# A chunked scan's decay completion moves from the state's part of a step to the output's, and the state gets a bank of its own

### Which function is being tuned?

```python
def ssd_scan(x, dt, a, bm, cm, h0):       # 16 heads x 64, 2 groups, state 128, chunks of 128 tokens
    acum = jnp.cumsum(dt * a.reshape(SSM_GROUPS, hg), axis=2)
    diff = acum[:, :, :, None] - acum[:, :, None, :]
    decay = jnp.exp(jnp.where(causal, diff, -jnp.inf))
    xdt = x * dt[..., None]
    cb = jnp.einsum('bclgn,bcsgn->bclsg', cm, bm)
    y_diag = jnp.einsum('bclsg,bclsgk,bcsgkp->bclgkp', cb, decay, xdt)
    to_end = jnp.exp(acum[:, :, -1:] - acum)
    chunk_states = jnp.einsum('bclgn,bclgk,bclgkp->bcgkpn', bm, to_end, xdt)
    chunk_decay = jnp.exp(acum[:, :, -1])
    def step(h, inp):
        s_c, d_c = inp
        return h * d_c[..., None, None] + s_c, h
    h_final, h_prev = lax.scan(step, h_init, (chunk_states, chunk_decay))
    y_off = jnp.einsum('bclgn,bcgkpn,bclgk->bclgkp', cm, h_prev, jnp.exp(acum))
    return y_diag + y_off, h_final
```

### Which lines change?

On TensorE `lift` of the next chunk goes from the end of the `state` part to the start of the `out` part; on ScalarE `exponents` goes the same way; on VectorE `out` comes ahead of the next chunk's `products`. In the first group the state is written to bank 3, no longer to bank 7, and the other units of that phase turn through banks 0 to 2. Both phases have the new order; the second group keeps bank 7 for both.

```diff
+    THREE = (0, 1, 2)
# TensorE
         def state(n):
             pe.wait_ge(*D.at("ssd", n, "xdtE"))
-            b = take((7,), ("psn", n), (D, ("ssd", n, "hT")))
+            b = take((3,) if n < 16 else (7,), ("psn", n), (D, ("ssd", n, "hT")))
...
         def memory_rows(kind, n, mt):
-            b = take(PROJ, (kind, n, mt), (A, ("mem", kind, n, mt)), (D, ("mem", kind, n, mt)))
+            b = take(THREE, (kind, n, mt), (A, ("mem", kind, n, mt)), (D, ("mem", kind, n, mt)))
...
         def keys_to_columns(n):
-            b = take(PROJ, ("kT", n), (A, ("mem", "kT", n)))
+            b = take(THREE, ("kT", n), (A, ("mem", "kT", n)))
# TensorE, third phase (the fourth likewise)
             elif it[0] == "state":
                 state(it[1])
+            elif it[0] == "out":
                 lift(it[1] + 1)
-            elif it[0] == "out":
                 out(it[1])
...
             else:
-                project(*it)
+                project(*it, banks=THREE)
# VectorE, third phase (the fourth likewise)
             elif it[0] == "out":
+                out(it[1])
                 products(it[1] + 1)
-                out(it[1])
# ScalarE, third phase (the fourth likewise)
             elif it[0] == "state":
+                state(it[1] + 1)
+            elif it[0] == "out":
                 exponents(it[1] + 1)
-                state(it[1] + 1)
```

More of the change, by code:

```diff
@@ L1968, in scalar_program @@
                 if it[1] < 31:
+                    state(it[1] + 1)
+            elif it[0] == "out":
+                if it[1] < 31:
                     exponents(it[1] + 1)
-                    state(it[1] + 1)
             elif it[0] == "exp":
```

### What does the profiler show before the change?

One profiled execution on the slowest core, in us unless ns is written; L12 is line 12 of the kernel. 1 busy time (PEld: TensorE's weight loads), 2 busy tenths in 40 slices (PEclk: granted clock), 3 DMA queues, 4 the chain that ended last, 5 costly groups with the idle time before them and its releaser, 6 DMA issues.

```text
span 1131.7 us, 18583 instructions; the slowest of 8 cores (1120.4 to 1131.7 us)
## 1 busy us (share of the span) xinstructions
PE 943.0 (83%) x6589; PEld 494.0 (44%) x6696; DVE 568.3 (50%) x968; ACT 533.1 (47%) x876; POOL 149.6 (13%) x177
## 2 busy tenths in 40 slices
PE   2798997978888788988776998899996879687997
PEld 1344453455444344444442443455553344343443
DVE  3589986055565354544577676235532523242332
ACT  3477774364554666665675521555551122213211
POOL 5000010011001000000000124010112023223210
PEclk9889998988999689997886999899998789897999
DMA  9922107249211010303010104954378868878731
GB/s 179 192 62 59 65 6 89 30 76 134 36 19 20 0 20 1 39 1 38 1 19 1 39 19 64 133 81 70 57 113 161 174 168 205 204 176 195 208 120 65
DMA packets 99671, 94.52 MB, mean 84 GB/s; under 512 B 6002, under 2 KB 80018, under 8 KB 99580
## 3 DMA queue, kind: packets, MB, share of 16 engines
q0 software_dynamic: 52928, 43.10, 28.6%
q1 hardware_dynamic: 46652, 50.22, 14.9%
HBM read 116.16 MB, written 20.24 MB: 121 GB/s over the span
## 4 chain that ended last, share of the span: by engine, by line
PE 55%; DVE 11%; DMA 11%; ACT 10%; issue 10%; SPq 1%; POOL 1%; DVEq 0%; ACTq 0%; POOLq 0%
PE pp L710 23%; PE pp L1080 11%; PE pp L978 5%; DVE mix L1278 3%; DMA hn<-w_out 3%; DMA o_ssm_s<-ar 3%; DMA ar<-st_ssm 2%; PE pp L837 2%; DMA mix<-x_p 2%; PE pp L833 2%; ACT ar L1937 1%; ACT ar L1885 1%; PE pp L1004 1%; PE pp L849 1%; PE pp L911 1%
## 5 line engine op out<-in xcount | busy, mean ns | idle before, releaser
L710 PE MATMUL pp<-hn,ring 128*128 128x512 bf16 (+1 forms) x1710 | 356.4, 360 | 16.5 <-ACT mix L1810 7.8
L710 PEld LDWEIGHTS pp<-hn,ring 128*128 128x128 bf16 x1760 | 154.8, 101 | 188.6 <-issue 40.9
L1278 DVE SCALAR_TENSOR_TENSOR mix<-pp,ar,mix 128x509 f32<-128x509 f32 (+1 forms) x144 | 97.4, 737 | 21.8 <-ACT mix L1754 21.4
L1080 PE MATMUL pp<-hn,mix 128*128 128x512 bf16 (+1 forms) x413 | 96.1, 381 | 0.4
L1611 DVE TENSOR_TENSOR ar<-pp,ar 128x512 f32<-128x512 f32 (+1 forms) x34 | 23.2, 690 | 140.3 <-PE pp L1080 137.4
L561 POOL TENSOR_TENSOR ar<-ar 128x1 f32<-128x1 f32 (+1 forms) x53 | 39.8, 751 | 389.3 <-DVE ar L1618 151.3
L1080 PE MATMUL pp<-ring,mix 128*128 128x512 bf16 (+1 forms) x281 | 76.6, 420 | 1.9 <-issue 1.0
L554 POOL DMA_DIRECT2D ring<-w_in x27 | 24.5, 910 | 325.5 <-PE pp L710 248.8
L2067 ACT CAST ar<-ar 128x512 bf16<-128x512 f32 x32 | 19.6, 618 | 99.7 <-DMA ar<-st_ssm 99.7
L1080 PEld LDWEIGHTS pp<-hn,mix 128*128 128x128 bf16 (+1 forms) x420 | 41.8, 100 | 50.8 <-issue 2.9
L978 PE MATMUL pp<-ring,hn 128*128 128x512 bf16 (+1 forms) x272 | 60.0, 380 | 0.5 <-ACT mix L1959 0.5
(11 more groups left out here) (300 smaller groups left out, 1611.7 us busy)
## 6 DMA issues: line engine op xcount, KB each, us to landing
ring<-w_in POOLq DMA_DIRECT2D x27, 512.0 KB, 9.4
mix<-x_p SPq DMA_DIRECT2D x16, 512.0 KB, 6.6
ar<-ck POOLq DMA_DIRECT2D x16, 512.0 KB, 5.9
ar<-x_p SPq DMA_DIRECT2D x16, 512.0 KB, 7.2
ar<-cv POOLq DMA_DIRECT2D x16, 512.0 KB, 8.2
ar<-st_ssm SPq DMA_DIRECT2D x32, 256.0 KB, 6.5
y_p<-ar SPq DMA_DIRECT2D x16, 512.0 KB, 4.6
o_ssm_s<-ar SPq DMA_DIRECT2D x32, 256.0 KB, 5.2
```

What stands on the lines that cost most here:

```text
L710: ins = e.matmul(bank(b)[:, 0:n], w[:, k, (c % 2) * 128:(c % 2) * 128 + 128], hnT[:, k, lo:lo + n], start=k == 0, stop=k == 7)
L1080: ins = e.matmul(bank(b)[:L], mixT[:, k, i * 128:i * 128 + L], wout(k)[:, half * 512:(half + 1) * 512], start=k == 0, stop=k == 23)
L1278: e.scalar_tensor_tensor(to, row[:, 0:509 + kk] if q == 0 else row[:, kk:kk + 509], cwc[:, c, 1 + kk:2 + kk], to, ALU.mult, ALU.add).then_ ...
```

### What were the times without the change?

| | before |
|---|---|
| time, median of 3 | 1140.61 us (1133.45 to 1142.29) |
| the profiled execution's own time | 1133.25 us |
| its span, slowest core | 1131.7 us |
| busy: TensorE, VectorE, ScalarE, GpSimd | 943.0, 568.3, 533.1, 149.6 us |
| granted TensorE clock, mean of that core | 0.916 |
| chain that ended last | TensorE 55%, VectorE 11%, DMA 11%, ScalarE 10%, issue 10% |

### Did it help?

The edit cost 1.6% of the run time.

The change made the kernel slower: 1156.39 us (median of 4 runs, 1153.98 to 1160.53) against 1139.86 us before, a ratio of 1.0158 with a 95% interval of 1.0104 to 1.0211. Forecast were 1122 us and a range of 1105 to 1136 us.

What follows compares the result with a forecast made beforehand. TensorE was taken to bound the kernel, with gaps waiting for ScalarE or VectorE. Gains of 15 us in the third phase and 4 us in the fourth, 19 us off 1140.6, gave 1122 us; range 1105 to 1136 us.

Steps and rivals of the forecast that it cites:

- the one on the banks: Third phase: three banks are enough for projections, at one eviction of 0.60 us per 1.89 us of matmuls; no cost counted.
- The counter-case that was named: Fourth phase: late second exponential delays VectorE's products and attention, 22 us over 15 steps, giving 1148 us; slower had chance 0.06.
- The sum for the third phase: Third phase: 13.3 us and 4.9 us of TensorE waits removed, 3 us given back, a gain of 15 us.
- the two terms: Third phase: moving the completion removes 13.3 us of first-exponential waits; the state's own bank removes 4.9 us of bank 7 waits.
- The sum for the fourth phase: Fourth phase: 4 us gained of 12.4 us of first-exponential waits, none of 11.8 us for bank 7, which stays shared.

### Why was the prediction wrong?

**The main cause** is a side effect of the banks and not the move of the completion. The third phase's other units were taken off the ring of banks 0 to 3. That ring is used again in the fourth phase, for the gates' projections in groups of four, and how far it had been turned decides with which bank each group begins: with bank 2 before the change, with bank 0 after it. Banks 0 and 1 hold attention's scores, which ScalarE's exponential has to read first. Six groups of gate projections stand behind attention's work, and each came to wait for that exponential: 16.3 us in all on core 0, where the row was 0.3 us before. Starting the ring at bank 0 in the kernel before, with nothing else changed, made it 2.4% slower (1161.76 us against 1133.58 us beside it); starting it at bank 2 in the changed kernel made that one 1.1% faster than before (1122.46 us against 1136.66 us beside it).

**The step that failed** is the one on the banks. The forecast asked whether three banks are enough for the projections of the third phase, at one eviction of 0.60 us per 1.89 us of matmuls, and put at nothing what taking these units off the ring of four does to the ring's later users. The first half holds: the third phase became shorter, and no row of a wait for an eviction came up there. The second half cost 26 us: the fourth phase was counted 4 us shorter and came out 26 us longer on core 0 (262.2 to 288.3 us), and 26 to 35 us longer on the eight cores. The ring's counter runs on through the program, so taking users away in one phase shifts the banks of all later users. It could have been read from the program: 30 units on the ring in the third phase, 30 mod 4 is 2, scores on banks 0 and 1.

**The wait's own sum is not all of it.** TensorE's waits in the fourth phase add up to 53.4 us before and 75.9 us with the change on core 7, and to 53.5 and 76.0 us on core 2: 22.5 us more on both, of which some 16 to 17 us are the new wait. The rest of the growth is time in which TensorE is busy, in the same matmuls: 4 us more on core 7, whose phase grew by 26 us at a granted clock of 0.84 before and after, and 10 us more on core 2, the slowest, whose phase grew by 33 us at a clock of 0.81 in place of 0.84. With the ring put back the clock of the phase is 0.87 to 0.89 on the eight cores, and with only the ring's start changed it is 0.83 to 0.84, against 0.84 to 0.87 before. No run moves the clock alone, so how much of the loss it carries stays open.

**The counter-case that was named** had a time near the measured one (1148 us) and the wrong mechanism: the second exponential behind other work on ScalarE, VectorE held up at the products, attention late, at 1.5 us a step. The changed profile could be taken for that, since ScalarE and VectorE do wait more in the fourth phase. But VectorE's wait of the products for the second exponential, the first link of that chain, did not grow. In the fourth phase on core 0, first before (365 to 626 us), then with the change (352 to 639 us):

```profile
DVE ar L1410 <- ACT ar L1889: 1.2, 1, 1.2
```

```profile
DVE ar L1411 <- ACT ar L1890: 1.1, 4, 0.3
```

And with the ring at bank 2, the new order in the fourth phase and the old one give ratios to before of 0.9892 and 0.9887, which can't be told apart. What looked like an effect of the order on three engines was TensorE standing before an occupied bank. Whether the new order adds a few us where the ring starts at bank 0 stays open (1.0158 with it, 1.0090 with the old, and the intervals just overlap).

**The sum for the third phase held in kind and was some us too high.** Forecast were 15 us: 13.3 us of waits for the first exponential and 4.9 us of waits for the shared bank taken away, and 3 us given back because the next rows wait for the later second exponential. On core 0 the first wait went from 13.3 to 5.8 us and not to nothing: 3.2 us of it stand before the first step, outside the loop that the change reorders. The 4.9 us are gone, and the wait for the second exponential grew by 2.9 us, as forecast. That is 9.5 us, and the phase is 10 us shorter, the step behind it 1.5 us. With the fourth phase put back as before, the kernel is 1.13% faster, about 13 us (6 to 20).

**That the two terms can be added** is not what the runs show. The order alone, with the state still in the shared bank, shortened the third phase by 4 us at most on any of the eight cores, and on core 0 not at all. There the output waited for the shared bank in 10 steps, where it had waited in 7 before, and TensorE's busy time grew by 4.8 us at a granted clock of 0.89 in place of 0.92, which took back the 5 us by which the waits were shorter. With a bank for the state as well the clock on core 0 was 0.93 and the phase 10 us shorter. That the bank raises the clock was not tried by itself.

**The sum for the fourth phase** had 4 us taken from the 12.4 us of waits for the first exponential. Nothing of it shows: that wait fell to 1.3 us, but with the ring put back the phase is 262.3 us on core 0 against 262.2 us before. Attention's matmuls wait longer instead: its scores for the exponential 10.3 us in place of 6.1 us, its transposes for VectorE 4.3 us in place of none.

**One agreement is luck.** The changed kernel with the ring put back took 1122.46 us, and 1122 us was the forecast. But the kernel before ran at 1136.66 us beside it, so by the ratio the gain is 12 us (9 to 16) and not the 19 us of the forecast.

A page of the Trainium skill (Perfetto Trace Analysis, Optimization Strategy) says that the same gap repeating on the engine that should be saturated can mean too few buffers for the next tile. The trace agrees with where that looks, a gap of 2.0 to 4.1 us before each of six groups, but not with the count: four banks serve these groups before and after, and only the one that comes first differs.

### What carries over to other kernels?

When a change takes users off a ring of buffers, or adds some, follow the ring's counter to the later phases that share it: the buffer with which a group begins, and who reads it then, can be worth more than the change itself (2.4% here, by one line that moves no instruction; of the four possible starts, banks 0 and 2 were measured). Where phases share buffers between rings, set the counter at the start of the phase, so that it doesn't hang on what ran earlier: that line took the changed kernel from 1.6% slower to 1.1% faster than before. And where a stretch that the diff hardly touches gets slower, look first for a wait that is new in TensorE's list, and ask what resource, not what order, stands behind it.

### What was not expected of the hardware?

Of the six groups of gate projections in the changed kernel, on core 0, five appear as 40 matmul records each. Three of them took 7.30 us at a granted clock of 1.00 (2.4 GHz), behind waits of 3.48, 2.35 and 2.35 us; one took 8.99 us at 0.81 behind 4.12 us, and one 9.46 us at 0.77 behind 2.01 us, each clock a mean of stretches at 2.4 and at 1.2 GHz. So the length of the wait just before does not tell at what clock the next group runs: behind the shortest wait the clock was lower than behind the longest. The matmuls of the whole fourth phase took 4 us more than before on one core and 10 us more on another; how much of this is the ring's doing was not tried by itself.
